# Four unrolled expert loops of a hybrid encoder kernel written as hardware loops

**Profile.** How to read it: one execution, slowest core, us unless ns; L and a number is a source line. 1 busy time by engine, 2 the same in 40 slices (tenths; PEclk the granted TensorE clock), 3 DMA queues, 4 the chain that set the end, 5 groups by cost and what they waited for, 6 DMA issues and landing times.

```text
span 2045.3 us, 57633 instructions
## 1 busy us (share of the span) xinstructions
PE 1876.9 (92%) x27004; PEld 1531.8 (75%) x27004; DVE 523.4 (26%) x1305; ACT 258.1 (13%) x556; POOL 198.3 (10%) x318
## 2 busy tenths in 40 slices
PE   8999998999989999898898888888999999999997
PEld 4445445777645578787598888888999999988886
DVE  2123123100035477664321102111121120202111
ACT  2112112000001344342000000000000000000000
POOL 1111110100001444422000000000000000000000
PEclk9999999999989999999899999999999999999999
DMA  9441340644541001002689988898999999999992
GB/s 364 141 165 66 140 160 23 208 165 152 152 164 31 11 19 32 13 14 89 247 321 368 339 326 326 334 332 324 386 385 376 390 391 373 371 366 359 382 375 87
DMA packets 137714, 473.90 MB, mean 232 GB/s; under 512 B 30105, under 2 KB 59057, under 8 KB 94465
## 3 DMA queue, kind: packets, MB, share of 16 engines
q1 hardware_dynamic: 134592, 460.05, 60.9%
q0 software_dynamic: 2080, 7.37, 1.1%
q10 hardware_dynamic: 800, 2.76, 0.3%
HBM read 460.04 MB, written 10.10 MB: 230 GB/s over the span
## 4 chain that ended last, share of the span: by engine, by line
PE 84%; DVE 6%; issue 5%; ACT 2%; DMA 2%; SPq 0%; POOL 0%; DVEq 0%; POOLq 0%
PE ps L685 29%; PE ps L1267 15%; PE ps L676 12%; PE ps L799 12%; PE ps L737 7%; PE ps L750 3%; PE ps L853 1%; PE ps L766 1%; DMA arena<-yd,arena 1%; PE ps L1197 1%; DVE arena L1871 1%; PE ps L1204 1%; PE ps L784 1%; DMA arena<-wqkv 0%; PE ps L961 0%
## 5 line engine op out<-in xcount | busy, mean ns | idle before, releaser
L685 PE MATMUL ps<-arena 128*64 128x96 f32 (+1 forms) x15104 | 649.2, 244 | 59.5 <-issue 55.5
L685 PEld LDWEIGHTS ps<-arena 128*64 128x64 f32 x15104 | 626.4, 136 | 79.8 <-issue 74.5
L676 PE MATMUL ps<-arena 128*128 128x128 f32 (+11 forms) x2114 | 332.7, 331 | 32.6 <-DVE arena L1858 9.2
L1267 PE MATMUL ps<-arena 128*64 128x96 f32 x7168 | 316.8, 245 | 31.5 <-issue 28.6
L1267 PEld LDWEIGHTS ps<-arena 128*64 128x64 f32 x7168 | 304.1, 136 | 40.0 <-issue 39.7
L676 PEld LDWEIGHTS ps<-arena 128*128 128x128 f32 (+4 forms) x2114 | 247.5, 186 | 109.2 <-issue 55.7
L799 PE MATMUL ps<-arena 128*128 128x512 f32 x576 | 253.6, 596 | 1.7 <-DMA arena<-wqkv 1.7
L2133 DVE TENSOR_TENSOR arena<-arena,ps 128x192 f32<-128x192 f32 x112 | 39.5, 355 | 714.2 <-ACT arena L1563 714.2
L799 PEld LDWEIGHTS ps<-arena 128*128 128x128 f32 x576 | 108.2, 192 | 128.6 <-issue 126.0
L737 PE MATMUL ps<-arena 128*128 128x256 f32 x704 | 154.1, 381 | 0.0
L737 PEld LDWEIGHTS ps<-arena 128*128 128x128 f32 x704 | 134.7, 192 | 20.2 <-issue 1.9
(11 more groups left out here) (246 smaller groups left out, 995.8 us busy)
## 6 DMA issues: line engine op xcount, KB each, us to landing
arena<-mw SPq DMA_DIRECT2D x336, 1024.0 KB, 8.2
arena<-wqkv SPq DMA_DIRECT2D x36, 1024.0 KB, 7.7
arena<-fw SPq DMA_DIRECT2D x32, 1024.0 KB, 6.4
arena<-wrkv SPq DMA_DIRECT2D x12, 1024.0 KB, 7.3
arena<-awo SPq DMA_DIRECT2D x4, 1024.0 KB, 6.2
arena<-bwo SPq DMA_DIRECT2D x4, 1024.0 KB, 9.8
xg<-arena POOLq DMA_DIRECT2D x8, 384.0 KB, 9.2
arena<-xg SPq DMA_DIRECT2D x7, 384.0 KB, 11.4
```

The source lines that it names most:

```text
L676: last = mm(o, a, b, start=(n == 0), stop=(n == len(pairs) - 1))
L685: last = mm(o[c], a[:, c], b, start=(n == 0), stop=(n == len(pairs) - 1))
L1267: last = mm(ps[c, 5 + o // 4, o % 4 * width:(o % 4 + 1) * width], w[:, k, o * P + c.start:o * P + c.stop], hidT[:, g % 2, k, 0:width], sta ...
```

**Old kernel.**

- median of three runs: 2039.9 us (2030.97 to 2047.08)
- the profiled execution's own time: 2047.08 us
- its span, first to last instruction: 2045.3 us
- PE busy: 1876.9 us, 92%
- all DMA: 473.90 MB, mean 232 GB/s
- the eight experts on PE: 1025.8 to 2029.1 us

**Computes.**

```python
def moe_swiglu(h, router, w13, w2):
    t = h.reshape(B * S, D)
    top_val, top_idx = lax.top_k((t @ router).astype(jnp.float32), TOP_K)
    gate = jax.nn.softmax(top_val, axis=-1)
    combine = jnp.einsum('tk,tke->te', gate, jax.nn.one_hot(top_idx, N_EXPERTS, dtype=jnp.float32))
    out = jnp.zeros_like(t)
    for e in range(N_EXPERTS):
        out = out + combine[:, e:e + 1].astype(t.dtype) * swiglu(t, w13[e], w2[e])
    return out.reshape(B, S, D)
```

**Patch.** The four unrolled loops become loops that the engines' sequencers run. What depends on i (semaphore values, DRAM addresses) is then worked out in registers at run time. The code for the last pair, SP's code for i = 0 and the loop over rows above CAP stay as they are.

```diff
@@ SP
-            for i in range(1, EXPERTS // 2 - 1):
+            with sp.Fori(1, EXPERTS // 2 - 1) as i:
                 for item in plan_e:
                     wait_free_e(sp, item[3], i)
                     expert_unit(item, i)
@@ PE
-            for i in range(EXPERTS // 2 - 1):
+            with pe.Fori(0, EXPERTS // 2 - 1) as i:
                 for e in range(2):
                     one_expert(i * 2 + e, e, i)
@@ ACT
-            for i in range(EXPERTS // 2 - 1):
+            with act.Fori(0, EXPERTS // 2 - 1) as i:
                 for e in range(2):
                     n = i * 2 + e
                     expert(n, CAP)
@@ DVE
-            for i in range(EXPERTS // 2 - 1):
+            with dve.Fori(0, EXPERTS // 2 - 1) as i:
                 for e in range(2):
                     n = i * 2 + e
                     expert(n, CAP, None, 1 - e)
```

**Outcome.** Change in run time: +3.0%.

| | before | after |
|---|---|---|
| median of 4 runs, us | 2040.3 (2031.0 to 2047.1) | 2101.6 (2094.6 to 2108.3) |
| ratio of medians, 95% interval | 1 | 1.0303 [1.025, 1.0356] |
| profiled execution, us (span) | 2047.1 (2045.3) | 2093.3 (2091.4) |
| eight experts in the trace, us | 1003.3 | 1050.2 |

The loops are slower by 3.0%. The experts account for the whole difference of the two profiled executions: 46.9 us of 46.3. The first answer is therefore the table of stretches, read against the earlier trace rows.

A forecast was written before the change was run, and what follows sets the result against it. Bound: PE, idle at 256-instruction block edges while code fetches wait behind weight DMAs. Experts 31.2 + jumps 16 + SP 9 = 56 us, added to a 2039.9 us median: 2096 us, range 2050 to 2126.

The forecast's parts named there:

- Edges: PE's code-block edges stay just after weight-unit starts in the loop, so its six experts run slow; expert 3 +20.9, expert 5 +16.6 us.
- First experts of a pass: Experts 2 and 4 begin with drained DMA queues after a jump and take 129 us each: -8.3 and +11.3 us.
- Jumps: PE's two jumps back each fetch the target, then stop again at the next edge: 8 us each, 16 in all (7.5 to 26).
- SP: Fused register operations of 186 ns ahead of SP's weight DMAs delay the data and lengthen PE's stops: 9 us (0 to 13).
- Register work of PE, and the branches of ACT, DVE and SP: PE's register operations hide behind its waits for code, and the other engines' loop branches don't delay PE: 0 us.
- Expert 6 and 7: After the loop, expert 6 turns fast after some five units, 121 us (-4.8); expert 7 takes 118 us (-4.5).
- Branches only: Rival: fast and slow experts have another cause, which the loop keeps; only the jumps cost, 16 us: 2056 us; chance 0.14.
- The fast side: Rival: SP issues later, so code fetches precede the weights in the loop too: 17 us faster, 2023 us; chance 0.07.
- Dearer: Rival: upper bounds hold for jumps and experts 2 and 4, PE's register work isn't hidden: 93 us, 2133 us; chance 0.14.

The follow-up runs named there:

- the shift: The changed kernel with 15 one-column matmuls (60 instructions) on PE ahead of expert 0, moving every block edge earlier: 2008.1 us, 0.983 of before.
- the late issue: The changed kernel, no PE instruction moved, SP's slot-free signal raised after a quarter of the next unit, so weight DMAs leave later: 2013.1 us, 0.9878 of before.
- The repeat: The full change timed again, on the same chip as a second run with only PE's loop: 2096.3 us, 1.0279 of before.

**Why the prediction came out as it did.**

The terms of the sum against the two profiled executions, in us. For experts 2 and 4 the stops of the jump and the slower loads behind them (7.5 + 1.4 and 7.3 + 2.7) are taken out of the stretch, which leaves 126.5 and 126.0, and stand in the row of the jumps.

| term | forecast | measured |
|---|---|---|
| experts 0 and 1 | 0 | +2.4, -1.9 |
| expert 2, edges | -8.3 | -10.8 |
| expert 3 | +20.9 | +20.0 |
| expert 4, edges | +11.3 | +8.3 |
| expert 5 | +16.6 | +15.5 |
| experts 6 and 7 | -4.8, -4.5 | -4.7, -0.8 |
| two jumps | 16 | 8.9 + 10.0 |
| SP's later issue | 9 | none seen in the stops |
| sum | 56 | 46.9 |

The forecast's 8 us a jump is net of a usual wait of 1.2 us at the second edge, and the measured 8.9 and 10.0 are not. Like for like the jumps come to 7.7 and 8.8 us, and experts 2 and 4 to 127.7 and 127.2 us against the 129 of the forecast.

*Edges.* Right in kind and nearly in size: the loop puts its six experts on the slow side, the turn moves to expert 6, and experts 3 and 5 come within 1.1 us. Shown by moving either partner alone (the shift, the late issue). Expert 1 came out at 135.1 and not 137.0, and the slow side takes 135 to 136 us in this execution, 134 to 139 in that of PE's loop alone; in the prediction it was read from one execution.

*First experts of a pass.* 129 us was chosen between expert 0's 126.5 and 137; they are like expert 0, 126 to 128. That the drained queues buy a stretch without waits was right (488 loads after the second jump).

*Jumps.* In kind right: a branch of PE of 3.7 and 4.7 us, and a second stop 24 loads later. Mis-sized twice: the stops are 7.4 us and not 6.5 + 2.65 = 9.15, and the lower clock after them, 1.4 and 2.7 us, was no part of the term. The two errors nearly cancel. For the branch itself the idle price of the earlier trace rows was the better row in after, and 6.5 us in other runs. In the six traces of looped kernels with whole weights the twelve taken branches last 3.66 to 6.36 us, four of them 5.7 or more; these are the late issue's:
```profile
L1295 PEldq COMPARE_BRANCH  x3: 83/6338/6357, 1264.4 to 1752.9; - x3
```
With half the weights they last 4.21 and 3.52 us, and the two stops of a jump sum to 6.8 and 5.4 us. So most of the price is there with half the traffic too; how much of the rest is the data ahead stays open.

*SP.* This is the step that failed, in its working. It read the price of a fused register operation from one row of 186 ns, an operation elsewhere in the program, and applied it to another place, where it took 37 ns. The delay of a unit is then 0.07 and 0.13 us, not 0.2 and 0.4. The stops of the slow experts are no longer with SP's loop than without it, by the sums above. The timed repeats alone don't exclude 9 us.

*Register work of PE, and the branches of ACT, DVE and SP.* Taken as 0, found as 0: the run with all loops but PE's has a ratio of 1.0001 for the latter, and for PE's operations the loops with half weights show it: their expert 3 takes 110.9 us without a wait, as unrolled.

*Expert 6 and 7.* Expert 6 was to turn after some five units; the last edge with a wait of more than 1 us is at 1872.68 us, seven edges in, two short ones of 0.3 and 0.7 us follow at its end, and the sum of the expert came out all the same. Expert 7 took 121.7 and not 118: between 1969 and 2004 us PE stops again seven times. Why it does so there is open.

*The total.* The sum of 56 was set against the profiled execution (2103) and then against the median (2096). The first missed by 10 us, about the size of the SP term, while the errors of the other terms cancel; the second by 5.6 on the other side, since the profiled execution of before was the slowest of its runs and that of after, beside the four of the table, faster than any of them. The repeat gave 2096.3. That the median lies so near the forecast owes as much to this spread as to the working.

*The rivals.* "Branches only" falls with experts 3 to 5 at 136 us. "The fast side" was wrong for the code as it stands; yet the mechanism exists, and 60 instructions in another place would have made it the result: 2008 us. "Dearer" had its bounds too high on each of its terms. The Trainium skill (Runtime: NRT & Kernel Launch, section "Instruction fetch mechanics") calls a block's crossing mostly hidden. On the fast side the traces agree: 256 loads from 1883.22 without a wait; on the slow side 45.7 us in 36 waits for two experts disagree. What tells the two apart in this kernel is whether a unit of weights was issued just ahead of PE's entry into the block.

*Open.* By what means a unit issued just ahead delays the fetch, when at one edge half the data delayed it as long, and what tips light transfers to the one or the other regime; what the other engines' loops cost on top of PE's; the stops that stay on the fast side; expert 7.

**What to carry to other kernels.**

Where PE's code streams in by DMA beside heavy weight traffic, look at the waits put to "issue": if they come at equal counts of instructions and not at units of data, compare the time at which PE enters a block with the time at which the next bulk transfer is issued, and move the issue (here a quarter of a unit later, 1.8% faster) rather than the code. A hardware loop over a body like this one, 42 blocks of code, saves no fetch, adds two stops at each jump back, and freezes the phase between code blocks and data units, so its cost or gain is mostly that of the phase it freezes (2.8% to 3.0% slower here, 1.7% faster with 60 instructions ahead). And price a register operation from the place where it runs, since one kind of it took 37 ns in one place and 186 ns in another.

**What the runs showed of the hardware that was not expected.**

- With half the weights, the same program has stretches with a stop at most block edges and stretches with none; the unrolled one left the first after 18 waits, the looped one never had it.
- SP's instruction for the second DMA of a unit can take up to 1.5 us in place of 0.4. In the unrolled kernel with half weights, from 1320 to 1480 us, the 13 second ones with a code packet starting along with them or up to 0.5 us before take 0.85 to 1.54 us, the other 17 take 0.43 to 0.79 us (ns min/median/max over both of a unit):
```profile
L473 SPq DMA_DIRECT2D arena<-mw x60: 328/380/1535, 1322.7 to 1476.2; - x60
```
- A stop of 4.12 us was followed by loads at half speed (24 in 1.90 us), one of 3.14 us was not (24 in 1.03 us); the two jumps cost 4.1 us by this.
- 15 tiny matmuls ahead of the experts make this kernel 0.6% faster unrolled and some 4.6% faster in loops, and 34 make the unrolled one 2% slower: a comparison of two versions of such a kernel measures the placement of the code along with the edit.
